# Modulation chunks in pairs, a shorter weights step in the attention, and identity products on TensorE in a two-block transformer kernel

### What does this kernel compute?

```python
def first_block(...):
    silu_c, silu_cc = jax.nn.silu(c), jax.nn.silu(c_ctx)
    for i in range(DEPTH):
        mx = (silu_c @ w_ada[i] + b_ada[i])[:, None, :]      # 6 vectors of 1024 for x
        mc = silu_cc @ w_ada[i] + b_ada[i]                   # and for the context
        sx1, ax1, gx1, sx2, ax2, gx2 = jnp.split(mx, 6, axis=-1)
        ...
        hx = modulate(rmsnorm(x, norm1_g[i]), sx1, ax1)
        px = hx @ w_in[i]
        ...

def diff_attention(q, keys, vals, lam, sub_g, lam_init):
    def block(qi):
        s = jnp.einsum('bqhcd,bkhcd->bhcqk', qi, keys) * scale
        p = jax.nn.softmax(s, axis=-1)
        w = p[:, :, 0] - lam * p[:, :, 1]
        return jnp.einsum('bhqk,bkhv->bqhv', w, vals)
    out = lax.map(block, qb)
    return rmsnorm(out, sub_g) * (1.0 - lam_init)

def second_block(x, ...):
    for layer in range(DEPTH):
        mix = hybrid_mixer(x, ...) if layer % 2 == 0 else recurrent_mixer(x, ...)
        x = layer_norm(DN_ALPHA * x + mix, ...)
        x = layer_norm(DN_ALPHA * x + sqrelu_mlp_2(x, ...), ...)
    return x
```

### What does the change do?

Four things are changed. The modulation chunks are taken two at a time: the attention's units have 12 places for a pair in the first layer and 8 in the second, a pair's 16 products alternate between the two chunks (each in two of the four column groups of 32), and one save and two spreading products (with four columns instead of two, chosen by a new constant) serve a pair. In the attention's weights step the first map is no longer divided by its sum: the second map's factor is made relative to it by one small operation, and the division is done where the result is saved from PSUM. `keep_warm` multiplies the identity by itself on TensorE, n times, into a bank that nobody reads then. It is called after the first two score products, around the spreading of each norm's root, and ahead of each layer norm's transposes, in all 76 products (layer_norm is called three times).

```diff
@@ constants
+    put(c, CONSTS, "pick4", np.array([[float(i % QUAD == v and i // (2 * QUAD) == w) for w in range(2)
+                                       for v in range(2)] for i in range(P)]))
@@ fills_at
-            n, f = len(units_of(segs)), len(fills_of(l))
+            n, f = len(units_of(segs)), len(fills_of(l)) // 2
             return (i + 1) * f // n - i * f // n if i < n else 0
@@ TensorE
+            def keep_warm(n, bank):
+
+                for _ in range(n):
+                    mm(psum[:, bank, 0:P], ident, ident, start=True, stop=True)
...
+            def modulation_pair(out):
+
+                ws = []
+                for c in range(2):
+                    n, slot = t.n["chunk"] + c, t.slot("chunk", RAW, c)
+                    pe.wait_ge(chunk_landed[slot], 16 * (n // RAW + 1))
+                    ws.append(raw[:, slot, :].rearrange("p (k n) -> p k n", k=KT))
+                for k in range(KT):
+                    for c in range(2):
+                        j = QUAD * (2 * c + k % 2)
+                        last = mm(out[j:j + QUAD, :], cond[:, k, :], ws[c][:, k, :], start=k < 2, stop=k >= KT - 2,
+                                  tile_position=(0, j))
+                last.then_inc(chunk_used, 2)
+                t.up("chunk", 2)
...
                 def spread_mods(f):
 
                     pe.wait_ge(ada_saved, t.next("ada_saved"))
+                    sums = psum[:, 5, 256 + 8 * f:264 + 8 * f].rearrange("p (c i v) -> p c i v", c=2, i=2)
                     for i in range(CC // P):
-                        n = 256 + 2 * (f * (CC // P) + i)
-                        last = mm(psum[:, 5, n:n + 2], ada_row[:, i * P:i * P + P], con("pick"),
+                        last = mm(sums[:, :, i, :], ada_row[:, i * P:i * P + P], con("pick4"),
                                   start=True, stop=True)
...
                 scores(1)
+                keep_warm(8 if segs == 2 else 3, 5)
...
-                        modulation(psum[:, 5, 0:CC])
+                        modulation_pair(psum[:, 5, 0:CC])
...
                 square_sums(KT - 1, TX)
+                keep_warm(4, 0)
                 spread_rms(TX)
+                keep_warm(8 if segs == 2 else 5, 0)
...
                     square_sums(KT - 1, TA)
+                    keep_warm(6, 0)
                     spread_rms(TA)
+                    keep_warm(8, 0)
...
             def layer_norm():
 
                 for tt in range(2):
+                    keep_warm(5, 5)
                     for half in range(2):
                         pe.wait_ge(xhat_ready, t.next("xhat_ready"))
@@ ScalarE, the attention's loop
                     if fills_at(i, l, segs):
+                        whole_chunk()
                         whole_chunk()
@@ VectorE
                 def weights(u):
                     dve.wait_ge(ex_ready, t.next("ex_ready"))
-                    b = 40 + 2 * (u % 4)
+                    b, r, share = 40 + 2 * (u % 4), 2 * (u % 8), 16 + u % 8
                     w0, w1 = exA[:, u % 3, 0:width(u)], exB[:, u % 2, 0:width(u)]
-                    recip(small[:, b:b + 2])
-                    tt_(small[:, b + 1:b + 2], small[:, b + 1:b + 2], lam[:, 0:1], ALU.mult).then_inc(dve_step, t.one("dve_step"))
+                    dve.reciprocal(small[:, r:r + 2], small[:, b:b + 2]).then_inc(dve_step, t.one("dve_step"))
                     dve.wait_ge(dve_step, t.at("dve_step"))
-                    ts(w0, w0, small[:, b:b + 1], None, ALU.mult).then_inc(dve_step, t.one("dve_step"))
+                    stt(small[:, share:share + 1], small[:, b:b + 1], lam[:, 0:1], small[:, r + 1:r + 2],
+                        ALU.mult, ALU.mult).then_inc(dve_step, t.one("dve_step"))
                     dve.wait_ge(dve_step, t.at("dve_step"))
-                    stt(w0, w1, small[:, b + 1:b + 2], w0, ALU.mult, ALU.add).then_inc(w_ready, t.one("w_ready"))
+                    stt(w0, w1, small[:, share:share + 1], w0, ALU.mult, ALU.add).then_inc(w_ready, t.one("w_ready"))
 
                 def save(u):
                     h, q = units[u]
                     dve.wait_ge(pv, t.next("pv"))
-                    dve.tensor_copy(qT[:, h, q * P:q * P + P], psum[:, 6 + u % 2, 0:VD]).then_inc(o_saved, t.one("o_saved"))
+                    r = 2 * (u % 8)
+                    ts(qT[:, h, q * P:q * P + P], psum[:, 6 + u % 2, 0:VD], small[:, r:r + 1], None,
+                       ALU.mult).then_inc(o_saved, t.one("o_saved"))
...
                     if fills_at(i, l, segs):
+                        next_lo()
                         next_lo()
```

More of the change, by code:

```diff
@@ L88 @@
 CONSTS, CONSTS_N = layout([
-    ("ident", P), ("ones", P), ("eps", 2), ("pick", 2), ("cos", 2 * QK), ("sin", 2 * QK),
+    ("ident", P), ("ones", P), ("eps", 2), ("pick", 2), ("pick4", 4), ("cos", 2 * QK), ("sin", 2 * QK),
     ("cos2", 2 * A_DH), ("sin2", 2 * A_DH)])
```

### Where does the old version spend its time?

The page is one execution under the profiler, slowest core; times in us unless marked ns, Lnnn a source line. Parts: engine busy times, 40 slices in busy tenths (PEclk is TensorE's granted clock), DMA queues, the critical chain, the costliest instruction groups (busy, mean ns, idle before and its releaser), DMA issues.

```text
span 2112.0 us, 36060 instructions
## 1 busy us (share of the span) xinstructions
PE 2029.6 (96%) x13834; PEld 1787.0 (85%) x13834; DVE 1384.0 (66%) x2182; ACT 1020.5 (48%) x2014; POOL 160.7 (8%) x174
## 2 busy tenths in 40 slices
PE   6999999999999999989998989999999999999998
PEld 5899656888788888879967989999997989887997
DVE  5699688435456455577987667776766445786455
ACT  5475575314432222358456454445824444675443
POOL 0000000000000100000000002223120111000110
PEclk8999999999999999999999999999999999999999
DMA  7322364222222222224255545555302455443553
GB/s 284 120 84 98 138 242 160 100 95 86 79 100 99 89 89 99 100 100 141 81 193 207 180 142 191 185 181 181 113 29 80 177 181 183 176 167 133 187 190 119
DMA packets 40895, 294.54 MB, mean 139 GB/s; under 512 B 4544, under 2 KB 4544, under 8 KB 5456
## 3 DMA queue, kind: packets, MB, share of 16 engines
q1 hardware_dynamic: 40464, 290.73, 38.4%
q0 software_dynamic: 320, 2.26, 0.3%
HBM read 291.93 MB, written 1.05 MB: 139 GB/s over the span
## 4 chain that ended last, share of the span: by engine, by line
PE 83%; DVE 9%; ACT 4%; DMA 2%; issue 1%; SPq 0%; DVEq 0%; ACTq 0%
PE psum L646 21%; PE psum L647 20%; PE psum L648 20%; PE psum L984 3%; PE psum L988 3%; PE psum L985 3%; DVE weights_lo L1926 2%; PE psum L1190 2%; PE psum L686 2%; PE psum L687 1%; PE psum L688 1%; ACT weights_hi L1329 1%; DMA raw_weights<-in_weights 1%; DVE small L2255 1%; PE psum L863 1%
## 5 line engine op out<-in xcount | busy, mean ns | idle before, releaser
L1926 DVE TENSOR_TENSOR weights_lo<-raw_weights,weights_hi 128x2048 fp32r<-128x2048 f32 x225 | 512.8, 2291 | 166.1 <-ACT weights_hi L1329 165.6
L1329 ACT ACTIVATE weights_hi<-raw_weights 128x2048 fp32r<-128x2048 f32 x225 | 429.0, 1910 | 157.1 <-DMA raw_weights<-in_weights 137.1
L2005 DVE SCALAR_TENSOR_TENSOR xT<-psum,mods,xT 128x256 f32<-128x256 f32 x408 | 181.2, 480 | 201.0 <-PE psum L648 197.7
L646 PE MATMUL psum<-h_hi,weights_hi 128*128 128x512 f32 (+1 forms) x832 | 280.1, 337 | 0.1
L647 PE MATMUL psum<-h_hi,weights_lo 128*128 128x512 f32 (+1 forms) x832 | 279.2, 336 | 0.0
L648 PE MATMUL psum<-h_lo,weights_hi 128*128 128x512 f32 (+1 forms) x832 | 278.0, 334 | 0.0
L2797 POOL TENSOR_TENSOR ffsq<-ff 128x256 f32<-128x256 f32 (+1 forms) x128 | 116.6, 912 | 1616.1 <-ACT ff L1416 1126.3
L646 PE MATMUL psum<-weights_hi,h_hi 128*128 128x256 f32 x704 | 197.5, 281 | 0.0
L647 PE MATMUL psum<-weights_lo,h_hi 128*128 128x256 f32 x704 | 195.6, 278 | 0.0
L648 PE MATMUL psum<-weights_hi,h_lo 128*128 128x256 f32 x704 | 195.6, 278 | 0.0
L646 PE MATMUL psum<-g_hi,weights_hi 128*128 128x256 f32 x688 | 193.7, 282 | 0.0
(11 more groups left out here) (419 smaller groups left out, 4309.5 us busy)
## 6 DMA issues: line engine op xcount, KB each, us to landing
raw_weights<-in_weights SPq DMA_DIRECT2D x273, 1024.0 KB, 4.8
staged_x<-in_x_rows SPq DMA_DIRECT2D x1, 2048.0 KB, 10.0
masks<-in_masks POOLq DMA_DIRECT2D x1, 1152.0 KB, 6.3
ln_rows<-in_ln_rows POOLq DMA_DIRECT2D x1, 1024.0 KB, 7.0
out<-outrow SPq DMA_DIRECT2D x4, 256.0 KB, 2.1
rows<-in_rows SPq DMA_DIRECT2D x1, 584.0 KB, 9.7
consts<-in_consts SPq DMA_DIRECT2D x1, 386.0 KB, 3.4
cols<-in_cols SPq DMA_DIRECT2D x1, 306.0 KB, 2.9
```

The costliest lines, as they stand in the source:

```text
L646: mm(out, *pair(wh, vh), start=i == 0, stop=False)
L1329: f(w_hi[:, s, :], raw[:, s, :], ACT.Copy).then_inc(hi_done, 1)
L1926: tt_(w_lo[:, s, :], raw[:, s, :], w_hi[:, s, :].bitcast(F32), ALU.subtract).then_inc(lo_done, 1)
L2005: last = stt(xT[:, m, c], b[:, c], mods[:, l, which + m, v:v + 1], xT[:, m, c], ALU.mult, ALU.add)
```

### How fast was the old version?

| | |
|---|---|
| median of 3 runs | 2111.35 us (2109.64 to 2112.52) |
| the profiled execution's own time | 2113.84 us |
| its span in the profile | 2112.0 us |
| mean granted TensorE clock | 0.981 |
| TensorE matmul (PE) busy | 2029.6 us, 96% |
| TensorE weight load (PEld) busy | 1787.0 us, 85% |
| VectorE (DVE) busy | 1384.0 us, 66% |
| ScalarE (ACT) busy | 1020.5 us, 48% |
| chain that ended last | PE 83%, DVE 9%, ACT 4%, DMA 2% |

### Did it help?

The kernel needs nearly the same time, 0.35% less.

The changed kernel takes 2103.76 us (median of 7 runs, 2103.11 to 2106.15) where the kernel before takes 2111.35 us beside it: ratio 0.9965, 95% interval 0.9956 to 0.9974. It is faster, by 7.6 us where 18 were forecast; the time itself lies inside the stated range.

A forecast was written before the change was run, and what follows sets the result against it. VectorE was taken to bound the first layer's attention, with TensorE close behind and first in the second layer. 2111.3 - 9 (attentions, net) - 9 (identity products) = 2093 us, 8 times in 10 between 2079 and 2106.

The forecast's parts named there:

- the stated range: Whole kernel: 8 times in 10 between 2079 and 2106 us, around a predicted 2093 us.
- 9 in all were forecast: Both attentions together: 9 us net, from 9 us in layer one and 4 in layer two, less about 2 per stage.
- VectorE bounds the first attention and loses more than TensorE lets through: First attention: VectorE, busy 35.8 of 40 us, loses some 13 us of rescaling plus half of 24 saves.
- About 2 us are given back at the end of each stage: Attention ends: chunks come free in twos and the next weights' loads start later, costing about 2 us each.
- TensorE loses every second spread: Attentions' modulation chunks: 12 spreads of 0.51 us go in layer one and 8 in layer two, 6 and 4 us.
- The identity products give 9 of 17 us by the clock: Norms, layer norms and attention's start: seven low-clock spells cost 17 us by estimate; identity products are taken to recover 9.
- Five products before a layer norm's transposes may be too few: Layer norms: five identity products at 0.27 us each, 1.3 us, may be too few, so 9 of 17 us are taken.

### Why was the prediction right about the direction and wrong about the size?

The main cause: the attentions' gain was lost at their ends to ScalarE's order. The change puts two splits of the next weight chunks (into high and low parts), each waiting for its load, in front of the last units' copies of turned weights, for which TensorE waits. TensorE then stood 6.2 us at the end of the first attention and 6.1 us at the end of the second, and the granted clock fell behind both (0.50 and 0.53 in windows of 4 us). With only those splits, ScalarE's and VectorE's halves, moved behind the work for the last units, the kernel took 2094.2 us instead of 2103.8. That this is close to the 2093 forecast is in part chance: the two attentions were then 6.3 and 5.3 us shorter in the trace than in the kernel before, where 9 in all were forecast, and the identity products were worth 6.1 and not 9. What the submitted change did gain, 7.6 us, is almost all the identity products': without them the kernel took 2109.8 us, which does not differ from the kernel before (ratio 0.9994, 0.9984 to 1.0004).

- **VectorE bounds the first attention and loses more than TensorE lets through; 9 us are gained in the first layer's and 4 in the second's.** Right in its parts up to the last units. The 0.49 us rescaling of a wide unit is gone, VectorE's busy time fell from 35.8 to 34.0 us in a stretch of 40, and the last units' weights were ready 9.8 and 8.9 us earlier than before.
- **About 2 us are given back at the end of each stage.** This is the step that failed. The prediction saw that chunks come free in twos and that the next loads start later, and priced it at 2 us a stage. Both attentions ended only 0.3 and 0.7 us shorter: some 9 and 8 us came back. It was priced as a late load that a matrix product waits for. It is a load that ScalarE waits for, in its order, with copies behind it that do not need the load, and TensorE waited 6.2 and 6.1 us for those copies. A run with the first layer's places for pairs four units earlier showed it: the weights were there in time, yet TensorE stood 3.9 us four units earlier, and the attention was no shorter (117.8 us against 117.4).
- **TensorE loses every second spread (the small products that bring a modulation row to all partitions): 6 and 4 us.** Mis-sized, and a loss as submitted. Two runs that differ in the pairs alone, both with the splits moved behind the last units, took 2094.2 us with pairs and 2097.1 us one at a time: not 10 us but about 3 by these medians and nearly 6 by the ratios to the kernel before (0.9915 and 0.9942), and the intervals overlap. In the order of the submitted kernel the chunks one at a time took 2097.4 us, 6 us less than the pairs. By subtraction the shorter weights step is then worth some 8 us (2111.4 - 2097.4 - 6.1); no run took it away alone.
- **The identity products give 9 of 17 us by the clock.** The mechanism is right and the term somewhat large: 2109.8 - 2103.8 = 6.1 us. The granted clock around a norm and a layer norm, 0.50 before, is 1.00 after, and 0.50 again without the products. The Trainium skill, "TensorE: Matmul & The Clock Gate", Part 1, What's actually happening, says that "the default state is throttled, and activity releases the throttle"; the trace agrees, with those three numbers.
- **Five products before a layer norm's transposes may be too few.** They were enough in the changed kernel's trace: the clock stayed at 1.00 in all three layer norms, and the stages with them became 1.9 and 4.6 us shorter, 6.5 of the 8.5 us between the two profiled spans. They are not always enough: with the same products and the splits moved behind the last units it fell behind two of them (0.73 in 1804 to 1808 us and 0.78 in 1900 to 1904). Where the term fell short was the norms. The first layer's gives 2.7 us against the run without the products (226.3 to 223.6 us), which beside the kernel before does not show, as the clock behind the attention is now down (in a run where it was up again there, the stage took 221.4). Ahead of the second layer's first norm the clock no longer falls, but the time to the second attention stays 498.4 us: there TensorE still waits 3.1 us for VectorE's low parts (3.6 before). In the second layer's second norm the clock still falls to 0.55: TensorE stands 2.3 us for ScalarE's squares before the identity products can begin. That wait alone does not settle it, as with the splits moved it is there too (2.3 us) and the clock stays at 1.00; why it differs stays open.

How one reads this in a profile of before: the wait for the copy was already there, 0.8 us in the first and 1.4 us in the second attention, right behind a split that had waited for its load. The question to put to that row was what happens to it when the units ahead run 9 us faster and the load does not, and when two loads stand in line instead of one.

The waits of TensorE around the first norm of the second layer, before and after, show a clock that was raised for nothing:

```profile
PE psum L686 <- DVE h_lo L1986: 3.6, 3, 2.9
...
PE psum L721 <- DVE root L1974: 2.0, 1, 2.0
```

```profile
PE psum L688 <- DVE h_lo L2016: 3.1, 6, 1.1
```

The Trainium skill, "TensorE: Matmul & The Clock Gate", Part 2, Step-by-step: what each phase is for, says of TensorE that it is the only engine that reorders; the trace agrees for ScalarE, whose copy of weights turned by 333.3 us ran at 342.11 us, behind two splits that it had nothing to do with.

### What carries over to other kernels?

When a stage is made faster, follow each engine's order at its end: an instruction that waits for a load and stands ahead of short work for another engine turns the whole gain into a wait, and the load does not come as much earlier as the short work (at the first attention's end the last split began 1.3 us earlier than before, the last units' weights were ready 9.8 us earlier). Move such an instruction behind the short work before batching what frees its buffer; here that was worth 9.5 us and the batching itself 3 to 6. With the chunks one at a time the same move gained nothing (2097.1 against 2097.4 us). Small products in TensorE's waits are worth placing where the granted clock falls and TensorE itself is what the next stage waits for; where another engine was, ahead of one norm, the higher clock bought nothing.

### What did the runs show of the hardware?

A single wait of 6 us cost more than its 6 us: in the first attention of the changed kernel the clock fell behind it and was still at 0.50 in 344 to 348 us, where a product of 512 columns began every 0.43 us instead of 0.23. The layer norms needed less than expected: five identity products (1.38 and 1.28 us) ahead of each half's transposes kept the clock at 1.00 in the changed kernel's trace, though not in that of every run with the same products. The timeline of TensorE at one of them:

```profile
1811.79 1.38 PE L701 MATMUL psum<-consts 128*128 128x128 f32 x10
1813.01 1.04 PE L1038 MATMUL psum<-consts,xhat 128*128 128x128 f32 x8
1813.88 1.28 PE L701 MATMUL psum<-consts 128*128 128x128 f32 x10
1816.09 1.37 PE L1038 MATMUL psum<-consts,xhat 128*128 128x128 f32 x8 [0.93 <-DVE xhat L2409]
```

They fill most of the waits: TensorE waits for the normalized rows 0.9 us in all here, and 3.3 us in the kernel before.
